# A first unit of weights in two transfers, two first tiles side by side, matmuls on zeros, and all first squares on ScalarE

## The chip, the cores and the metric

The kernel is one program that runs on all 8 cores of one Trainium2 chip, each core with its own slice of the tokens and without any exchange between them. The time is the device time of the slowest core in microseconds (us). Cores 0 to 3 are one die, cores 4 to 7 the other. Each core has TensorE (matmul, called PE in the profile; its weight loads are PEld), VectorE (DVE), ScalarE (ACT), GpSimd (POOL) and SyncE (SP), which here only issues transfers.

## What is computed

One step of a two-layer decoder trunk on 512 prompt tokens and 8 samples of 8 tokens. Only its first operation matters here:

```python
def rmsnorm(x, g):
    xf = x.astype(jnp.float32)
    y = xf * lax.rsqrt(jnp.mean(xf * xf, axis=-1, keepdims=True) + NORM_EPS)
    return (y * g.astype(jnp.float32)).astype(x.dtype)

def swiglu(h, w_gu, w_down):
    g, u = jnp.split(h @ w_gu, 2, axis=-1)
    return (jax.nn.silu(g) * u) @ w_down

x = x + 0.5 * swiglu(rmsnorm(x, ffn1_norm[layer]), ffn1_w_gu[layer], ffn1_w_down[layer])
```

Behind it follow a Mamba-2 mixer, a second SwiGLU, the projection of keys and values, and the second layer with windowed attention and two more SwiGLUs. The model width is 1024, the hidden width 2816, everything is float32.

## The kernel before, in words

Each core holds 512 token columns. The activations `x` lie in SBUF as 8 k-tiles of 128 features by 512 tokens. Every float32 product is made of three matmuls in the faster type fp32r: a value is split into a high part (ScalarE's copy into fp32r) and a low part (VectorE's difference), and high*high, high*low and low*high are added up in PSUM. A weight "unit" is 128 output features by 8 k-tiles, 512 KB; there are 345 of them, and TensorE goes through them in one fixed order. Unit n is loaded by SyncE into `wraw` (3 slots at this stage, `load(n)`, L456), its high part is made by ScalarE (`split_hi`, L907, into `whi`, 4 buffers), its low part by VectorE (`split_lo`, L1297, into `wlo`). A reload of a slot waits until the low part of the unit before it is made.

The start, which the change touches: SyncE issues unit 0 (L458), then the k-tiles of `x` (L460) with unit 1 behind k=2 and unit 2 behind k=5. ScalarE splits unit 0, then for each k makes the high part of x times the gain of the norm (`gained`, L911), with unit 1 behind k=3 and unit 2 behind k=7. VectorE follows it with the low parts (`gained_lo`, L1303). The order on each engine is the order in which the program writes it. TensorE's `gate_up("gu0", ...)` runs unit 0 (8 k-steps of 3 matmuls of 128x512 each, L486), waiting at each k for `xg_lo`, then unit 1, and then `norm` (L524): a matmul in plain float32 of ones against `sqsum`, which adds the squares over the partitions. The norm's factor is applied only when a tile leaves PSUM: ScalarE takes the root (`rms`, L915), VectorE the reciprocal (L1308), and then VectorE evicts tile 0 (L1325) and only then makes the low part of unit 4 (L1331). ScalarE makes the high part of unit 4 behind the root (L933).

The squares of x: k=0 and the even ones by ScalarE (L1268, L1270), the odd ones by GpSimd (L1875) as soon as their k-tile lands; VectorE adds them up in 7 steps (L1728). With 6 PSUM banks in rotation, unit 6 is the first that needs tile 0 evicted.

Of the kernel before, what the change touches and what calls it, by code (L numbers as in the profile page):

```python
# [19 lines left out]
F32 = mybir.dt.float32  # L20
F32R = mybir.dt.float32r
ALU = mybir.AluOpType
ACT = mybir.ActivationFunctionType

CORES = 8
P = 128
D_MODEL, D_FF = 1024, 2816
SEQ, DEC_BATCH, DEC_SEQ = 512, 8, 8
NK, NF = D_MODEL // P, D_FF // P
# [15 lines left out]
T = SEQ  # L45
# [52 lines left out]
BLOCK = 512  # L98
# [43 lines left out]
PLAN, TILE, WIDTH, BANKS, BEFORE, BLOCKS = plans()  # L142
# [6 lines left out]

SLOTS, ARENA_SLOTS, X_SLOTS, LAST_SLOTS = 3, 7, 7, 4  # L150
ARENA_FROM, X_FROM, LAST_FROM = PLAN["out"] + 9, PLAN["gu1"] + 6, PLAN["gu2"] + 17
ALL_SLOTS = SLOTS + ARENA_SLOTS + X_SLOTS + LAST_SLOTS


# [57 lines left out]
def build(nc, w, x_in, params, consts, att_consts, dt_params, dt_mask, conv_state, ssm_state_t, cache_kt, cache_v, cache_head,  # L212
          cache_kv, final_gain, y_out, ssm_out, conv_out, kv_out, kv_kept_out, cum_rows):
    with ExitStack() as ctx:

        sb = Map(nc, SBUF_BASE)
        x = sb("x", [P, NK, T])
        xhl = sb("xhl", [P, 2, NK, T], F32R)
        xhi, xlo = xhl[:, 0], xhl[:, 1]
        wraw = [sb(f"wraw{s}", [P, UNIT * P]) for s in range(SLOTS)]  # L220
        whi = [sb(f"whi{s}", [P, UNIT * P], F32R) for s in range(NSPLIT)]
        wlo = [sb(f"wlo{s}", [P, UNIT * P], F32R) for s in range(NSPLIT)]
# [6 lines left out]
        sq = sb("sq", [P, CBUF])  # L229
# [10 lines left out]
        firstsq = nc.alloc_sbuf_tensor_at("firstsq", [P, NK - 1, T], F32, offset=ffn.at - 4 * (NK - 1) * T)  # L240
# [80 lines left out]
        where_late = Map(nc, SBUF_BASE + 4 * NK * T)  # L321
        wraw += [where_late(f"wraw{s}", [P, UNIT * P]) for s in range(SLOTS + ARENA_SLOTS + X_SLOTS, ALL_SLOTS)]
        assert where_late.at <= SBUF_BASE + 4 * NK * (T + 3 * NL)
# [26 lines left out]
        bank = [psum[:, b, :] for b in range(8)]  # L350

        def tile_of(m, c0=0, c1=T):
            return bank[BANKS[m]][:, c0:c1]
# [5 lines left out]
        def sem(name):  # L359
            return ctx.enter_context(nc.semaphore(name))  # L360

        raw_loaded = [sem(f"raw_loaded{s}") for s in range(ALL_SLOTS)]
        weights_hi, units_done, evicted = sem("weights_hi"), sem("units_done"), sem("evicted")
        weights_lo, weights_lo_pool = sem("weights_lo"), sem("weights_lo_pool")
        x_loaded = [sem(f"x_loaded{k}") for k in range(NK)]
        prm_loaded, cst_loaded, eps_set = sem("prm_loaded"), sem("cst_loaded"), sem("eps_set")
        xg_hi, xg_lo = sem("xg_hi"), sem("xg_lo")
        squared, sumsq, norm_sum, rms_ready, rstd_ready = (sem(v) for v in ("squared", "sumsq", "norm_sum", "rms_ready", "rstd_ready"))
        first_squared = [sem(v) for v in ("first_squared_even", "first_squared_odd")]
        silu_ready, h_ready, h_hi, h_lo = sem("silu_ready"), sem("h_ready"), sem("h_hi"), sem("h_lo")  # L370
        hB_lo, side_kept, side_added, half_added = (sem(v) for v in ("hB_lo", "side_kept", "side_added", "half_added"))

# [47 lines left out]
        def lo_done(n):  # L420

            return weights_lo_pool if n in POOL_LO else weights_lo, LO_COUNT[n]
# [14 lines left out]
        @block.sync  # L437
        def _(sp):
            def load(n):
                if SLOT_BEFORE[n] is not None:  # L440

                    sp.wait_ge(*lo_done(SLOT_BEFORE[n]))
                elif n == NEW_ARENA:

                    sp.wait_ge(y_step, 4 * NX)
                elif n == NEW_X:

                    sp.wait_ge(units_done, PLAN["gu1"])
                    sp.wait_ge(evicted, TILE["gu1"])
                elif n == NEW_LAST:  # L450

                    sp.wait_ge(units_done, PLAN["gu2"])
                    sp.wait_ge(xc_lo, NK)
                    sp.wait_ge(xt_made, 2)
                cols = slice(0, WIDTH[n] * P)
                sp.dma_start(wraw[SLOT[n]][:, cols], w[n, :, cols]).then_inc(raw_loaded[SLOT[n]], 16)  # L456

            load(0)  # L458
            for k in range(NK):
                sp.dma_start(x[:, k, :], x_in[:, k, :]).then_inc(x_loaded[k], 16)  # L460
                if k in (2, 5):
                    load(1 if k == 2 else 2)
            for n in range(3, PLAN["end"]):
                load(n)
            for h in range(2):
                cols = slice(h * BLOCK, (h + 1) * BLOCK)
                sp.wait_ge(y_ready, h + 1)
                sp.dma_start(y_out[:, cols], yt[0:NO, cols]).then_inc(y_stored, 16)
            sp.wait_ge(y_stored, 32)
# [3 lines left out]
        def _(pe):  # L473
# [39 lines left out]
            x_parts = cols_of(xhi, xlo)  # L513
            late_parts = cols_of(xhl_late[:, 0], xhl_late[:, 1], LATE)
            ALL = ((0, T),)
# [3 lines left out]
            def norm(e, c0):  # L519
# [3 lines left out]
                    pe.wait_ge(cst_loaded, 16)  # L523
                pe.matmul(bank[NORM_BANK][:, c0:T], cst[:, C_ONES:C_ONES + P], sqsum[:, c0:T], start=True, stop=True).then_inc(norm_sum, 1)  # L524

            def gate_up(ph, wide, c0):
                n, m = PLAN[ph], TILE[ph]
                for i in range(2 * NF):
                    k_wait = (xg_lo, NK * XSPLIT[ph]) if i == 0 else None
                    if wide:  # L530
                        wide_unit(n + i, m + i, 0, xhl_late, LATE, True, True, k_wait=k_wait)
                    else:
                        split_unit(n + i, m + i, 0, x_parts, ALL, True, True, k_wait=k_wait)
                    if i == 1:
                        norm(NORM[ph], c0)

            def down(ph, wide):
# [359 lines left out]
        def _(act):  # L897
            act.dma_start(prm[:], params).then_inc(prm_loaded, 16)

            def split_hi(n):  # L900
                if n >= PLAN["end"]:
                    return
                act.wait_ge(raw_loaded[SLOT[n]], 16 * LOAD[n])
                if n >= NSPLIT:
                    act.wait_ge(units_done, n - NSPLIT + 1)
                cols = slice(0, WIDTH[n] * P)
                act.activation(whi[n % NSPLIT][:, cols], wraw[SLOT[n]][:, cols], ACT.Copy).then_inc(weights_hi, 1)  # L907
# [347 lines left out]
                split_hi(n + 3)  # L1255
                token_square(e, 1)

            split_hi(0)
            act.wait_ge(prm_loaded, 16)
            act.wait_ge(eps_set, 1)  # L1260
            for k in range(NK):
                act.wait_ge(x_loaded[k], 16)
                gained(k, G_FFN1, 0)
                if k == 4:
                    act.dma_start(cst[:], consts).then_inc(cst_loaded, 16)
                if k in (3, 7):
                    split_hi(1 if k == 3 else 2)
            act.activation(sqsum[:, 0:T], x[:, 0, :], ACT.Square).then_inc(sumsq, 1)  # L1268
            for k in range(2, NK, 2):
                act.activation(firstsq[:, k - 1, :], x[:, k, :], ACT.Square).then_inc(first_squared[0], 1)  # L1270
            split_hi(3)
            gate_up("gu0", 0, 0, hAhi)
            residual("down0", 3, G_MIX, 0)
# [17 lines left out]
        def _(dve):  # L1291
            def split_lo(n):
                if n >= PLAN["end"] or n in POOL_LO:
                    return
                dve.wait_ge(weights_hi, n + 1)
                cols = slice(0, WIDTH[n] * P)
                dve.tensor_tensor(wlo[n % NSPLIT][:, cols], wraw[SLOT[n]][:, cols], whi[n % NSPLIT][:, cols].bitcast(F32),  # L1297
                                  ALU.subtract).then_inc(weights_lo, 1)
# [414 lines left out]
                turned_lo(e, G_FFN2 + NK, 0)  # L1713
                split_lo(n + 3)

            split_lo(0)
            dve.wait_ge(prm_loaded, 16)
            conv_params = prm[:, G_CONVB:NPARAM]
            dve.tensor_scalar(conv_params, conv_params, 0.5, None, ALU.mult).then_inc(conv_prm, 1)
            for k in range(NK):  # L1720
                gained_lo(k, G_FFN1, 0, 0)
                if k in (3, 7):
                    split_lo(1 if k == 3 else 2)
            for k in range(1, NK):

                dve.wait_ge(first_squared[k % 2], (k + 1) // 2)
                dve.wait_ge(sumsq, k)
                dve.tensor_tensor(sqsum[:, 0:T], sqsum[:, 0:T], firstsq[:, k - 1, :], ALU.add).then_inc(sumsq, 1)  # L1728
            split_lo(3)
# [16 lines left out]
            for h in range(2):  # L1746
                cols = slice(h * BLOCK, (h + 1) * BLOCK)
# [5 lines left out]
        def _(pool):  # L1753
            def split_lo(n):
                if n in POOL_LO:
                    pool.wait_ge(weights_hi, n + 1)
                    for half in range(2):
                        cols = slice(half * BLOCK, (half + 1) * BLOCK)
                        done = pool.tensor_tensor(wlo[n % NSPLIT][:, cols], wraw[SLOT[n]][:, cols],  # L1759
                                                  whi[n % NSPLIT][:, cols].bitcast(F32), ALU.subtract)  # L1760
                    done.then_inc(weights_lo_pool, 1)
# [101 lines left out]
            def attention_inputs():  # L1863
# [5 lines left out]
                pool.dma_start(VT[:, 2, :], cache_v).then_inc(att_loaded, 16)  # L1869
                pool.dma_start(Chead[:], cache_head).then_inc(att_loaded, 16)  # L1870

            pool.memset(eps[:], EPS).then_inc(eps_set, 1)
            for k in range(1, NK, 2):
                pool.wait_ge(x_loaded[k], 16)
                pool.tensor_tensor(firstsq[:, k - 1, :], x[:, k, :], x[:, k, :], ALU.mult).then_inc(first_squared[1], 1)  # L1875
            pool.dma_start(kv_kept_out, cache_kv).then_inc(cache_moved, 16)
            squares(1, TILE["down0"], 0)
            mixer()
# [231 lines left out]
```

## Time and profile before

| | us |
|---|---|
| median of 3 runs | 1102.98 (1102.2 to 1103.7) |
| the profiled execution | 1105.65 |
| span of its slowest core (core 4) | 1103.8 |
| spans of the other cores | 1094.9 to 1098.9 |
| TensorE busy in core 4 | 1053.7 (95%) |
| VectorE, ScalarE, GpSimd busy | 787.5, 601.2, 269.5 |

The span is the time from the first to the last instruction of a core. All times in a timeline are counted from it. TensorE is the busy engine from its first matmul to the end; the first of 40 equal slices of the page (27.6 us each) is the one in which its busy share is low (0.5), and of the chain that ended last 73% is TensorE.

### The profile page before, as it was taken

To read this page: it belongs to the slowest core of one execution; us is meant where nothing else is said; L and a number is where in the kernel's file an instruction comes from. 1 tells how busy PE (TensorE), PEld (TensorE's weight loads), DVE (VectorE), ACT (ScalarE), POOL (GpSimd) and SP (SyncE) were. 2 spreads that over 40 slices of the span, in tenths; PEclk is the share of its full clock that TensorE was granted. 3 is DMA by queue.
4 is the path that set the end of the run, shared out by engine and by line. 5 is a ranking of instruction groups with operands and counts; after the bars stand their busy time and mean duration, and the time that the engine had idled before them with its cause. 6 is when DMAs were issued, how large, how long until landed. Compare 5 with 4: busy or idle time off the path is not lost.

```text
span 1103.8 us, 15485 instructions; the slowest of 8 cores (1094.9 to 1103.8 us)
## 1 busy us (share of the span) xinstructions
PE 1053.7 (95%) x5681; PEld 864.2 (78%) x5681; DVE 787.5 (71%) x1336; ACT 601.2 (54%) x990; POOL 269.5 (24%) x267
## 2 busy tenths in 40 slices
PE   5999999999999999899999988999999999898997
PEld 3888888888888788788787888999999666565664
DVE  6644444443344488799999977988778999857996
ACT  5423332222222255556575755776656888868875
POOL 2000000000122221246655635222123910540000
PEclk9999999999999998999999999999999999989999
DMA  7422222232323254433333258997675999987990
GB/s 225 132 98 96 96 96 96 96 91 87 105 91 91 80 168 130 93 92 93 109 102 110 84 168 266 324 333 270 212 235 173 318 340 326 328 299 249 327 319 11
DMA packets 53266, 192.01 MB, mean 174 GB/s; under 512 B 6208, under 2 KB 6368, under 8 KB 52920
## 3 DMA queue, kind: packets, MB, share of 16 engines
q1 hardware_dynamic: 51000, 181.20, 50.8%
q0 software_dynamic: 1904, 9.35, 3.3%
q8 instruction: 45, 0.74, 0.3%
q10 hardware_dynamic: 288, 0.49, 0.2%
q14 instruction: 29, 0.24, 0.1%
HBM read 188.37 MB, written 3.13 MB: 174 GB/s over the span
## 4 chain that ended last, share of the span: by engine, by line
PE 73%; DVE 13%; ACT 5%; DMA 5%; issue 4%; SPq 1%; DVEq 0%; ACTq 0%
PE psum L486 37%; PE psum L723 16%; PE psum L504 11%; PE psum L505 5%; DMA wraw<-w 3%; DVE wlo L1297 2%; DVE cacc L1383 2%; ACT whi L907 2%; DMA x<-x_in 1%; DVE yd L1482 1%; PE psum L839 1%; PE psum L600 1%; DVE xdd L1438 1%; DVE hends L1473 1%; PE psum L613 1%
## 5 line engine op out<-in xcount | busy, mean ns | idle before, releaser
L907 ACT ACTIVATE whi<-wraw 128x1024 fp32r<-128x1024 f32 (+1 forms) x345 | 358.2, 1046 | 310.7 <-PE psum L486 240.5
L1297 DVE TENSOR_TENSOR wlo<-wraw,whi 128x1024 fp32r<-128x1024 f32 (+1 forms) x306 | 374.2, 1236 | 111.1 <-ACT whi L907 107.9
L486 PE MATMUL psum<-xhl,whi 128*128 128x512 f32 (+1 forms) x1104 | 341.6, 392 | 14.7 <-DVE xhl L1303 12.4
L486 PEld LDWEIGHTS psum<-xhl,whi 128*128 128x128 f32 x1104 | 206.2, 192 | 57.2 <-issue 14.6
L486 PE MATMUL psum<-xhl,wlo 128*128 128x512 f32 (+1 forms) x552 | 213.9, 388 | 0.0
L1759 POOL TENSOR_TENSOR wlo<-wraw,whi 128x512 fp32r<-128x512 f32 x78 | 101.9, 1335 | 86.9 <-ACT whi L907 86.8
L486 PEld LDWEIGHTS psum<-xhl,wlo 128*128 128x128 f32 x552 | 105.8, 192 | 21.1
L504 PE MATMUL psum<-xhl_late,whi 128*128 128x400 f32 x352 | 104.0, 365 | 1.1 <-DVE xhl_late L1303 1.1
L505 PE MATMUL psum<-xhl_late,wlo 128*128 128x200 f32 x352 | 89.7, 255 | 0.0
L723 PE MATMUL psum<-whi,xchi 128*72 128x512 f32 (+1 forms) x200 | 76.5, 382 | 3.6 <-DVE xclo L1620 3.3
L723 PE MATMUL psum<-wlo,xchi 128*72 128x512 f32 (+1 forms) x200 | 75.6, 378 | 0.0
L723 PE MATMUL psum<-whi,xclo 128*72 128x512 f32 (+1 forms) x200 | 75.5, 377 | 0.0
L486 PE MATMUL psum<-hAhi,wlo 128*128 128x512 f32 x176 | 69.5, 395 | 0.0
L486 PE MATMUL psum<-hAhi,whi 128*128 128x512 f32 x176 | 69.5, 395 | 0.0
L486 PE MATMUL psum<-hAlo,whi 128*128 128x512 f32 x176 | 69.5, 395 | 0.0
L504 PEld LDWEIGHTS psum<-xhl_late,whi 128*128 128x128 f32 x352 | 66.1, 188 | 1.5 <-DVE xhl_late L1303 1.3
L505 PEld LDWEIGHTS psum<-xhl_late,wlo 128*128 128x128 f32 x352 | 67.3, 191 | 0.0
L1771 POOL TENSOR_TENSOR sqsum<-x 128x512 f32<-128x512 f32 x1 | 1.0, 1031 | 253.0 <-DVE x L1357 253.0
L1383 DVE SCALAR_TENSOR_TENSOR cacc<-cbuf,prm,cacc 128x521 f32<-128x521 f32 (+1 forms) x72 | 56.7, 788 | 4.3 <-ACT cacc L959 2.1
L1325 DVE TENSOR_TENSOR up<-psum,rstd 128x512 f32<-128x512 f32 x22 | 15.2, 691 | 61.8 <-PE psum L486 61.7
L504 PE MATMUL psum<-hBhl,whi 128*128 128x400 f32 x176 | 51.8, 363 | 0.0
L1325 DVE TENSOR_TENSOR silu<-psum,rstd 128x512 f32<-128x512 f32 x22 | 15.2, 691 | 44.3 <-PE psum L486 44.2
(281 smaller groups left out, 1810.1 us busy)
## 6 DMA issues: line engine op xcount, KB each, us to landing
wraw<-w SPq DMA_DIRECT2D x329, 512.0 KB, 7.8
wraw<-w SPq DMA_DIRECT2D x16, 384.0 KB, 3.4
A<-cum_rows POOLq DMA_DIRECT2D x16, 200.0 KB, 5.0
x<-x_in SPq DMA_DIRECT2D x8, 256.0 KB, 9.3
hends<-ssm_state_t POOLq DMA_DIRECT2D x1, 2048.0 KB, 13.0
ssm<-hends POOLq DMA_DIRECT2D x1, 2048.0 KB, 16.0
kv_kept<-cache_kv POOLq DMA_DIRECT2D x1, 480.0 KB, 4.8
cst<-consts ACTq DMA_DIRECT2D x1, 370.5 KB, 6.7
```

The source lines that it names most:

```text
L486: done = pe.matmul(tile_of(m, c0, c1), wt[s][:, k * P:(k + 1) * P], rhs[r](UNIT * a + k, c0, c1), start=first and k == 0 and i == 0, stop= ...
L504: pe.matmul(wide(m, 0, 2), whi[s][:, k * P:(k + 1) * P], rhs[:, :, UNIT * a + k, own], start=first and k == 0, stop=False)
L505: done = pe.matmul(wide(m), wlo[s][:, k * P:(k + 1) * P], rhs[:, 0, UNIT * a + k, own], start=False, stop=last and k == WIDTH[n] - 1)
L600: done = pe.transpose(out, xs[p % 2][:, c:c + length], ident)
L613: pe.matmul(bank[5][:, 0:P], Btm[rows, g, i, :], xdd[rows, i, :], start=i == FAR_TILES[0], stop=i == FAR_TILES[-1])
L723: done = pe.matmul(bank[bank_of][0:NO, 0:cols], src[m][:, k, :], wt[s][:, kk * cols:(kk + 1) * cols], start=k == 0 and j == 0, stop=k == k ...
L839: done = pe.matmul(bank[bank_of][0:NO, 0:BLOCK], src[m][:, k, :], wt[n % NSPLIT][:, kk * BLOCK:(kk + 1) * BLOCK], start=k == 0 and j == 0, ...
L907: act.activation(whi[n % NSPLIT][:, cols], wraw[SLOT[n]][:, cols], ACT.Copy).then_inc(weights_hi, 1)
L1297: dve.tensor_tensor(wlo[n % NSPLIT][:, cols], wraw[SLOT[n]][:, cols], whi[n % NSPLIT][:, cols].bitcast(F32), ALU.subtract).then_inc(weight ...
L1325: dve.tensor_tensor(out[:, c0:T], acc, rstd[:, c0:T], ALU.mult).then_inc(side_added if f else evicted, 1)
L1383: dve.scalar_tensor_tensor(cacc[ci % 2][:, i0:CLEN], cbuf[ci % 2][:, i0 + tap:CLEN + tap], prm[:, G_CONVW + CONV * c + tap:G_CONVW + CONV ...
L1759: done = pool.tensor_tensor(wlo[n % NSPLIT][:, cols], wraw[SLOT[n]][:, cols], whi[n % NSPLIT][:, cols].bitcast(F32), ALU.subtract)
```

## The change

The first transfer holds only the first half of unit 0 (k-tiles 0 to 3), then come x k=0, the second half of unit 0, x k=1, unit 1, x k=2 to 7, unit 2. ScalarE and VectorE split the two halves of unit 0 apart and unit 1 behind k=1. TensorE multiplies zeros 5 times in plain float32 into a bank that nothing reads, then runs k=0 to 3 of unit 0, k=0 to 3 of unit 1, and then k=4 to 7 with both units at each k. The norm's matmul moves from behind unit 1 to behind unit 2. ScalarE makes all 8 squares, behind the high part of unit 2; GpSimd makes none and sets the zeros instead.

```diff
+IDLE_MATMULS = 5
@@ SyncE
-                cols = slice(0, WIDTH[n] * P)
+                cols = slice(BLOCK if n == 0 else 0, WIDTH[n] * P)
                 sp.dma_start(wraw[SLOT[n]][:, cols], w[n, :, cols]).then_inc(raw_loaded[SLOT[n]], 16)
-            load(0)
+            sp.dma_start(wraw[0][:, 0:BLOCK], w[0, :, 0:BLOCK]).then_inc(first_raw, 16)
             for k in range(NK):
                 sp.dma_start(x[:, k, :], x_in[:, k, :]).then_inc(x_loaded[k], 16)
-                if k in (2, 5):
-                    load(1 if k == 2 else 2)
+                if k in (0, 1, 7):
+                    load((0, 1, 7).index(k))
@@ TensorE
+            def first_products(k):
+                for i, (wt, src) in enumerate(((whi, xhi), (whi, xlo), (wlo, xhi))):
+                    pe.matmul(tile_of(0), wt[0][:, k * P:(k + 1) * P], src[:, k, :], start=k == 0 and i == 0, stop=False)
+
             def gate_up(ph, wide, c0):
                 n, m = PLAN[ph], TILE[ph]
-                for i in range(2 * NF):
+                if ph == "gu0":
+                    pe.wait_ge(zeros_set, 1)
+                    for _ in range(IDLE_MATMULS):
+                        pe.matmul(bank[6], sq[:, 0:P], sq[:, 0:T], start=True, stop=True)
+                    pe.wait_ge(first_lo, 1)
+                    for k in range(NK // 2):
+                        pe.wait_ge(xg_lo, k + 1)
+                        first_products(k)
+                    for i, ks in ((1, range(4)), *((i, (k,)) for k in range(4, NK) for i in range(2))):
+                        if (i, ks[0]) == (0, 4):
+                            pe.wait_ge(*lo_done(0))
+                        split_unit(n + i, m + i, 0, x_parts, ALL, True, True, ks, (xg_lo, 0))
+                for i in range(2 if ph == "gu0" else 0, 2 * NF):
...
-                    if i == 1:
+                    if i == (2 if ph == "gu0" else 1):
                         norm(NORM[ph], c0)
@@ ScalarE
-            split_hi(0)
+            act.wait_ge(first_raw, 16)
+            act.activation(whi[0][:, 0:BLOCK], wraw[0][:, 0:BLOCK], ACT.Copy).then_inc(first_hi, 1)
...
-                if k in (3, 7):
-                    split_hi(1 if k == 3 else 2)
+                if k == 0:
+                    act.wait_ge(raw_loaded[0], 16)
+                    act.activation(whi[0][:, BLOCK:2 * BLOCK], wraw[0][:, BLOCK:2 * BLOCK], ACT.Copy).then_inc(weights_hi, 1)
+                if k in (1, 7):
+                    split_hi(1 if k == 1 else 2)
             act.activation(sqsum[:, 0:T], x[:, 0, :], ACT.Square).then_inc(sumsq, 1)
-            for k in range(2, NK, 2):
-                act.activation(firstsq[:, k - 1, :], x[:, k, :], ACT.Square).then_inc(first_squared[0], 1)
+            for k in range(1, NK):
+                act.activation(firstsq[:, k - 1, :], x[:, k, :], ACT.Square).then_inc(first_squared, 1)
@@ VectorE (the low parts in the same order as the high parts)
-            split_lo(0)
+            dve.wait_ge(first_hi, 1)
+            dve.tensor_tensor(wlo[0][:, 0:BLOCK], wraw[0][:, 0:BLOCK], whi[0][:, 0:BLOCK].bitcast(F32), ALU.subtract).then_inc(first_lo, 1)
...
-                if k in (3, 7):
-                    split_lo(1 if k == 3 else 2)
+                if k in (1, 7):
+                    split_lo(1 if k == 1 else 2)
@@ GpSimd
+            pool.memset(sq[:, 0:T], 0.0).then_inc(zeros_set, 1)
             pool.memset(eps[:], EPS).then_inc(eps_set, 1)
-            for k in range(1, NK, 2):
-                pool.wait_ge(x_loaded[k], 16)
-                pool.tensor_tensor(firstsq[:, k - 1, :], x[:, k, :], x[:, k, :], ALU.mult).then_inc(first_squared[1], 1)
```

## Rows read from the trace of the kernel before

**Rows 1.** Span and mean granted TensorE clock of two cores.

```profile
core 2: 1097.4 us, clock 0.994
core 4: 1103.8 us, clock 0.985
```

**Rows 2.** Timeline of TensorE, core 4: start us, length us, engine, line, count, idle before.

```profile
11.21 1.19 PE L486 MATMUL psum<-xhl,whi 128*128 128x512 f32 x2 [11.21 <-DVE xhl L1303]
...
16.96 0.73 PE L486 MATMUL psum<-xhl,whi 128*128 128x512 f32 x2 [0.37 <-DVE xhl L1303]
...
20.93 0.62 PE L486 MATMUL psum<-xhl,whi 128*128 128x512 f32 x2
...
26.62 1.12 PE L524 MATMUL psum<-sqsum,cst 128*128 128x512 f32 x2
...
28.04 0.40 PE L486 MATMUL psum<-xhl,wlo 128*128 128x512 f32 x1
...
38.50 0.62 PE L486 MATMUL psum<-xhl,whi 128*128 128x512 f32 x2
```

**Rows 3.** Timeline of ScalarE, core 4.

```profile
7.17 1.06 ACT L907 ACTIVATE whi<-wraw 128x1024 fp32r<-128x1024 f32 x1 [4.70 <-DMA wraw<-w]
8.60 2.24 ACT L911 ACTIVATE xhl<-x,prm 128x512 fp32r<-128x512 f32 x3 [0.38 <-DMA x<-x_in]
12.54 0.72 ACT L911 ACTIVATE xhl<-x,prm 128x512 fp32r<-128x512 f32 x1 [1.70 <-DMA x<-x_in]
...
19.85 1.66 ACT L1270 ACTIVATE firstsq<-x 128x512 f32<-128x512 f32 x3
```

**Rows 4.** Timeline of SyncE's queue, core 4: the issue of unit 1.

```profile
2.61 0.61 SPq L456 DMA_DIRECT2D wraw<-w  x1
```

**Rows 5.** Line L456 from 2 to 3.3 us, core 4: that issue's time to landing.

```profile
DMA to landing us min/median/max: 9.3/9.3/9.3
```

**Rows 6.** Timeline of VectorE, core 4.

```profile
8.26 1.22 DVE L1297 TENSOR_TENSOR wlo<-wraw,whi 128x1024 fp32r<-128x1024 f32 x1 [8.26 <-ACT whi L907]
...
9.53 2.86 DVE L1303 SCALAR_TENSOR_TENSOR xhl<-x,prm,xhl 128x512 fp32r<-128x512 f32 x3
...
21.10 5.46 DVE L1728 TENSOR_TENSOR sqsum<-sqsum,firstsq 128x512 f32<-128x512 f32 x7
26.48 1.22 DVE L1297 TENSOR_TENSOR wlo<-wraw,whi 128x1024 fp32r<-128x1024 f32 x1
28.50 3.35 DVE L1308 RECIPROCAL rstd<-rstd 128x512 f32<-128x512 f32 x1 [0.80 <-ACT rstd L915]
...
32.50 1.22 DVE L1297 TENSOR_TENSOR wlo<-wraw,whi 128x1024 fp32r<-128x1024 f32 x1
```

**Rows 7.** All eight low parts of x, core 4: duration ns min/median/max.

```profile
L1303 DVE SCALAR_TENSOR_TENSOR xhl<-x,prm,xhl x8: 736/810/1534, 9.5 to 19.3; 128x512 fp32r<-128x512 f32 x8
```

**Rows 8.** Timeline of GpSimd, core 4: the first of its four squares.

```profile
9.48 1.04 POOL L1875 TENSOR_TENSOR firstsq<-x 128x512 f32<-128x512 f32 x1 [8.64 <-DMA x<-x_in]
```

**Rows 9.** Timeline of TensorE, core 1.

```profile
14.54 0.74 PE L486 MATMUL psum<-xhl,whi 128*128 128x512 f32 x2
...
17.18 0.74 PE L486 MATMUL psum<-xhl,whi 128*128 128x512 f32 x2 [1.67 <-DVE xhl L1303]
```

**Rows 10.** Stretches of core 1: stretch, length, PE busy, PEclk, DMA share, GB/s.

```profile
14.40:17.80 3.40, 1.73 (x7) 1.00 1.01 302
17.80:21.20 3.40, 3.40 (x10) 0.51 0.98 330
21.20:26.00 4.80, 4.80 (x23) 0.99 0.50 134
```

**Rows 11.** The same stretch late in the kernel, first core 4, then core 2.

```profile
960.00:984.00 24.00, 22.07 (x174) 0.79 1.01 339
...
960.00:984.00 24.00, 19.51 (x189) 1.00 1.01 347
```

More of the change, by code:

```diff
@@ L368, in build @@
         squared, sumsq, norm_sum, rms_ready, rstd_ready = (sem(v) for v in ("squared", "sumsq", "norm_sum", "rms_ready", "rstd_ready"))
-        first_squared = [sem(v) for v in ("first_squared_even", "first_squared_odd")]
+        first_squared, zeros_set = sem("first_squared"), sem("zeros_set")
+        first_raw, first_hi, first_lo = (sem(v) for v in ("first_raw", "first_hi", "first_lo"))
         silu_ready, h_ready, h_hi, h_lo = sem("silu_ready"), sem("h_ready"), sem("h_hi"), sem("h_lo")
@@ L1721, in _ @@
                 gained_lo(k, G_FFN1, 0, 0)
-                if k in (3, 7):
-                    split_lo(1 if k == 3 else 2)
+                if k == 0:
+                    dve.wait_ge(weights_hi, 1)
+                    dve.tensor_tensor(wlo[0][:, BLOCK:2 * BLOCK], wraw[0][:, BLOCK:2 * BLOCK], whi[0][:, BLOCK:2 * BLOCK].bitcast(F32),
+                                      ALU.subtract).then_inc(weights_lo, 1)
+                if k in (1, 7):
+                    split_lo(1 if k == 1 else 2)
             for k in range(1, NK):
-                dve.wait_ge(first_squared[k % 2], (k + 1) // 2)
+                dve.wait_ge(first_squared, k)
                 dve.wait_ge(sumsq, k)
```

## Prediction

> **What bounds the kernel now.** I read the spans of the cores first. They lie between 1094.9 and 1103.8 us, and core 4 is the slowest [rows 1]; all sums below are made on it. The page then shows TensorE busy for 95% of the span and its only poor slice at the start, so I read the timelines of the first 40 us, engine by engine. What the reader is to see there is one number, the start of unit 4 on TensorE at 38.50 us [rows 2]. From there on the changed kernel runs the same instructions in the same order, and every transfer waits on work of its own core, so whatever is won or lost up to unit 4 is moved along to the end.
>
> The 38.50 us are made up so. TensorE starts at 11.21, when the low part of x k=0 is made [rows 2]. Two matmuls take 1.19 us there and 0.73 us at 16.96 [rows 2]: TensorE begins on the lower of its two clock levels, 1.2 GHz, and is on 2.4 GHz from 16.96 on (the granted clock is not recorded as low before its first change, so the lengths are what tells it). It waits three times for the low parts of x and starts unit 1 at 20.93. Then come the norm's matmul at 26.62, unit 2, unit 3 and unit 4. The third matmul of unit 2 starts at 28.04, which is normally 0.45 us behind the first, so the norm's matmul holds TensorE for 0.97 us, and a k-step at 2.4 GHz is (38.50 - 27.59) / 16 = 0.68 us [rows 2].
>
> **Part 1: order of the transfers and split of unit 0.** Unit 0 lands at 7.1 us before, x k=0 at 8.6 [rows 3]. Put 256 KB of weights first and x k=0 behind them, and x k=0 stands where the end of unit 0 stood, at 7.1. High part 0.72, low part about 0.75 [rows 3, 7], hand-over 0.15: TensorE can start k=0 near 9.1 instead of 11.21, if the gains (a transfer of ScalarE's) have landed too. That is 2.1 us, but it is not the gain, since k=2 is now late. Unit 1 stands ahead of x k=2 in all three queues of work: SyncE's, ScalarE's and VectorE's. It was issued at 2.61 and landed 9.3 us later, at 11.9 [rows 4, 5], with x k=0 to 2 ahead of it; now x k=2 is behind, and it lands between the 10.1 at which x k=2 was taken up by ScalarE (8.60 + 2.24 - 0.72) and 11.9 [rows 3]. I take the middle, 11.0. Its high part needs 1.06 [rows 3], its low part 1.14 (8.26 to the next instruction at 9.40, which the 1.22 of the row overlaps) [rows 6], the low part of x k=2 0.75 and the hand-over 0.15. So k=2 starts at 14.1, bounds 13.2 and 15.0. The low parts of k=3 to 7 follow each 0.7 to 0.8 us, and each k feeds one or two k-steps of 0.68; ScalarE took x k=3 up at 12.54 [rows 3], so none of them is late. From 14.1 on TensorE has 14 of its 16 k-steps left and never waits: 14 x 0.68 = 9.5 us, the end of unit 1 at 23.6 if the clock is 2.4 GHz. Before, it ended at 20.93 + 8 x 0.68 = 26.4. That would be 2.8 us.
>
> **Part 2: the matmuls on zeros and the clock.** No row shows a matmul ahead of the data. Five float32 matmuls at 0.97 us [rows 2] are 4.9 us at 2.4 GHz and 9.7 at 1.2. They start near 1.4 us (a clearing by GpSimd stands ahead; its cost lies between 0.1 and the 1.04 us of a product of this size [rows 8]), and the clock rose within 5.4 us of nearly unbroken work before [rows 2], so they end near 8.5, bounds 6.3 and 11.1. Even the late end costs nothing, since k=2 is not there before 14.1. So k=0 and k=1 run at 2.4 GHz, which is worth nothing by itself, for TensorE waits behind them anyway. What counts is the level at 14.1. From 8.5 to 14.1 TensorE works two k-steps, 1.4 us of 5.6. On core 1 it worked 1.73 us of 3.40 around a pause of 1.67 us, and the granted clock then went from 1.00 to 0.51, for 3.4 us of unbroken work [rows 9, 10]. The new stretch is much emptier, so I expect the fall there. Unbroken work from 14.1 on then starts at 1.2 GHz. The rows for how long give 3.4 us (core 1) [rows 10] and up to 5.4 us (core 4, 11.21 to 16.59, where the idle time before 16.96 begins) [rows 2]. Half of it is lost: 1.7 to 2.7 us, I take 2.2. No fall at all is the bound below, 0; a fall that comes just ahead of 14.1 with two such stretches, 6.8 us, is the bound above, 3.4. The end of unit 1 is then 23.6 + 2.2 = 25.8, against 26.4: 0.6 us of the 2.8 is left.
>
> **Part 3: the norm behind unit 2.** Its matmul moves from 26.62 to 25.8 + 8 x 0.68 = 31.3. The squares are no longer a limit: the last of VectorE's 7 sums ended near 26.5 (21.10 + 5.46) and TensorE waited for it [rows 6]; ScalarE's four more squares at 0.55 [rows 3] put its last near 23.5, VectorE's last sum near 25.3, covered by unit 2 to 31.3. Without that cover (the norm behind unit 1) they would cost nothing either. But another chain loses its cover. Behind the norm stand ScalarE's root, VectorE's reciprocal of 3.35 us, the eviction of tile 0 and only then the low part of unit 4. Before, that ended at 32.50 + 1.22 = 33.7, which is 7.1 us behind the start of the norm's matmul, 7.2 with the hand-over [rows 2, 6], and unit 4 was not due before 38.50. Now only unit 3 lies between: unit 4 is due 0.97 + 8 x 0.68 = 6.4 us behind the norm. So a wait of 0.8 us is new. ScalarE's high part of unit 4 is inside the same chain. Unit 5's low part comes 2.5 us behind unit 4's, one unit of 5.4 us later due, so there is no second wait, and unit 6, the first that needs a bank back, is far off.
>
> **Part 4: squares off GpSimd.** One low part of x took 1534 ns, the shortest 736 [rows 7]; the long one starts at 9.53, GpSimd's first square at 9.48 [rows 6, 8]. So the square held VectorE up by 0.8 us on the way to TensorE's first matmul. With it gone each low part is 0.7 to 0.75, which is what I used above. The Trainium skill (SBUF — State Buffer, section "Who interferes with whom") says that a VectorE instruction with two SBUF inputs and a GpSimd instruction that reads SBUF block each other whole; by that rule all four squares of 1.04 us could be given back, 4.2 us of VectorE's time, where the rows show 0.8 for the one on the path. In the new order either value ends ahead of k=2's wait for unit 1, so the sum is the same by both.
>
> **The sum.** New start of unit 4: 14.1 + 9.5 + 2.2 (clock) + 5.4 (unit 2) + 7.2 (norm to unit 4) = 38.4 to 38.5, against 38.50. The change wins 2.8 us of order, gives 2.2 back to the clock and 0.8 to the norm's chain, and wins the 0.2 us that TensorE waited for the sums: nothing in sum. The profiled execution took 1105.65, the median of the runs is 1102.98; a difference of 0 leaves the median at 1103.0.
>
> **Rivals.**
> A, the forecast: 1103.0. The clock falls in the sparse stretch.
> B, the clock stays at 2.4 GHz, for which speaks that core 4 spent 3.97 us on 4 k-steps from 16.96 to 20.93, so 1.2 us of it idle, and kept the level [rows 2], and against it that this was 31% idle and the new stretch is 75%. Then unit 4 starts 2.2 us earlier, 1100.8; with unit 1 landing at the early bound 0.9 less, 1099.9.
> C, slower: the fall comes late in the sparse stretch, so that TensorE stays at 1.2 GHz until nearly 21 us: 3.4 instead of 2.2, and unit 1 landing at its late bound adds 0.9, in all 2.1 us, 1105.1. It decides from the point where the lower level outlasts 18.5 us (14.1 + 4.4, twice the 2.2 taken).
> D, the start doesn't show: the time is that of the slowest of 8 cores, and which one that is, is set late. Core 4 has a mean granted clock of 0.79 from 960 to 984 us, core 2 one of 1.00 [rows 11], 0.21 x 24 = 5 us, more than all of the above. Then 1103.0 as well.
>
> **How the numbers follow.** A 0.50, B 0.18, C 0.12, D 0.20. A measurement of this kernel can tell about 0.2%, 2.2 us, from no change. Faster by more than that: half of B (it lies at the bound) and a tenth of A and D for the clock's chance, 0.17. Slower by more: half of C and a tenth less of A and D, 0.12. Within: 0.71. The range has 2.7 us below (B with some scatter) and 2.3 above (C): 1100.3 to 1105.3; the runs before spread by 1.5 alone.
>
> **What would show it.** Right: k=2 of unit 0 starting near 14, a granted clock of 0.50 somewhere between 10 and 20 us on most cores, the norm's matmul near 31, and a wait of 0.8 us for the low part of unit 4, which starts near 38.5. Wrong: a clock that stays at 1.00 from 9 us on (B), unit 1 landing outside 10.1 to 11.9, matmuls on zeros that outlast 14 us, or any new wait of TensorE between unit 4 and the end.

## The result and the profile after

The changed kernel is slower. Its median is 1106.91 us (22 runs) against 1103.88 us for the kernel before (22 runs of the same sessions); the ratio is 1.0027, with a 95% interval of 1.0019 to 1.0036, so some 3 us. The forecast was no change (1103.0, at most 1105.3); it stood on a median of 1102.98 from 3 runs of the kernel before, so 0.9 of the 3.9 us between forecast and measurement is the other measurement of that kernel. The ratios use the fast runs alone, since in some executions the cores of a die run some per cent longer at a lower granted clock.

The slowest core of the profiled execution is core 6, span 1105.1 us; core 4, on which the prediction was summed, has 1103.5. First the page's busy times:

```profile
PE 1061.1 (96%) x5691; PEld 868.1 (79%) x5691; DVE 785.0 (71%) x1337; ACT 604.0 (55%) x995; POOL 266.4 (24%) x264
```

TensorE is busy 7 us longer here than on core 4 before, and 6.0 us of that are the matmuls on zeros; it says nothing yet on the loss. The loss is in the timeline of the start. TensorE on core 6 of the changed kernel (start us, length us, line, count, idle before; L539 are the zeros, L531 the first two units):

```profile
1.32 5.97 PE L539 MATMUL psum<-sq 128*128 128x512 f32 x10 [1.32 <-POOL sq L1901]
7.15 0.70 PE L531 MATMUL psum<-xhl,whi 128*128 128x512 f32 x2
...
13.17 1.22 PE L531 MATMUL psum<-xhl,whi 128*128 128x512 f32 x2 [5.08 <-DVE xhl L1327]
...
16.00 1.22 PE L531 MATMUL psum<-xhl,whi 128*128 128x512 f32 x2 [1.19 <-DVE xhl L1327]
...
33.56 1.02 PE L527 MATMUL psum<-sqsum,cst 128*128 128x512 f32 x2
...
40.69 0.70 PE L489 MATMUL psum<-xhl,whi 128*128 128x512 f32 x2 [0.63 <-DVE wlo L1321]
```

They answer to [rows 2]. k=0 starts at 7.15, earlier than the 9.1 forecast. But k=1 waits 5.08 us, k=2 starts at 16.00 instead of 14.1, the norm's matmul at 33.56, and the last line is unit 4: it waits 0.63 us for its low part and starts at 40.69. On core 4, k=2 and unit 4 are

```profile
17.32 1.22 PE L531 MATMUL psum<-xhl,whi 128*128 128x512 f32 x2 [1.13 <-DVE xhl L1327]
...
42.32 0.70 PE L489 MATMUL psum<-xhl,whi 128*128 128x512 f32 x2 [0.63 <-DVE wlo L1321]
```

against 38.50 for unit 4 before. The median over the 8 cores is 38.0 before and 40.77 after: 2.8 us, nearly all of the 3 us measured. So the loss is made before unit 4 and carried along, as the prediction's frame said.

Why is k=1 late? ScalarE on the same core, which answers to [rows 3] (bracket: idle time and who ended it):

```profile
5.50 0.72 ACT L931 ACTIVATE xhl<-x,prm 128x512 fp32r<-128x512 f32 x1 [0.67 <-DMA x<-x_in]
10.96 0.63 ACT L1289 ACTIVATE whi<-wraw 128x512 fp32r<-128x512 f32 x1 [4.74 <-DMA wraw<-w]
...
12.97 1.06 ACT L927 ACTIVATE whi<-wraw 128x1024 fp32r<-128x1024 f32 x1 [0.64 <-DMA wraw<-w]
```

It waits 4.74 us for a transfer, the second half of unit 0 (2.2 to 4.7 us on the 8 cores), and takes up unit 1 at 12.97, where 11.0 was assumed with 11.9 as its late end. On core 4:

```profile
14.29 1.06 ACT L927 ACTIVATE whi<-wraw 128x1024 fp32r<-128x1024 f32 x1 [0.58 <-DMA wraw<-w]
```

The transfers themselves are late. What runs beside them shows in GpSimd's timeline:

```profile
0.74 0.53 POOL L1901 MEMSET sq<- 128x512 f32 x1 [0.29 <-POOLq L2110]
1.20 0.10 POOL L1902 MEMSET eps<- 128x1 f32 x1
1.34 0.69 POOL L1903 DMA_DIRECT2D kv_kept<-cache_kv  x1
```

The copy of the kept rows of the cache (`kv_kept<-cache_kv`, 480 KB from memory to memory) is issued at 1.34 us. In the program text it stands behind GpSimd's squares, and before the change it was issued at 18.78 on core 4, because the last square waited for x k=7:

```profile
18.78 0.74 POOL L1876 DMA_DIRECT2D kv_kept<-cache_kv  x1
```

With the squares moved to ScalarE nothing holds it any more. The queues of core 6 in the first 12 us of the changed kernel (packets, MB, share of the 16 engines' time; q1 are the loads of x and weights, q0 GpSimd's):

```profile
DMA packets 961, 2.30 MB, mean 192 GB/s; under 512 B 112, under 2 KB 240, under 8 KB 945
...
q1 hardware_dynamic: 785, 1.70, 54.2%
q0 software_dynamic: 32, 0.49, 25.5%
```

The same core in the kernel before, where q0 has no line yet:

```profile
DMA packets 1285, 2.78 MB, mean 232 GB/s; under 512 B 136, under 2 KB 264, under 8 KB 1285
...
q1 hardware_dynamic: 1141, 2.68, 76.3%
```

The loads moved 0.98 MB less in 12 us, twice what the copy moved; in the medians over the 8 cores it is 1.68 MB against 2.49, so 0.81 MB less. The engines of core 6 spent 25.5% of their time on the copy, 3.1 us of 12, the most of the 8 cores (21.0% the least).

And the clock: stretches of the same core (stretch, length, PE busy, granted clock, DMA share, GB/s), which answer to [rows 10]:

```profile
11.00:14.40 3.40, 1.23 (x3) 0.50 1.00 243
14.40:21.20 6.80, 5.61 (x13) 0.50 1.00 333
21.20:26.00 4.80, 4.80 (x22) 0.99 0.63 230
```

It was on 1.2 GHz for 10.2 us, and on all 8 cores for 6.8 or 10.2 us, starting between 11.0 and 14.2.

### The profile page after: what moved, and what is told of

It reads as the page before. It is cut to its first block, busy times and chain, and to the rows that moved or that the text cites. A ratio compares the mean times of both kernels' runs of the same rounds, so it can differ in the third digit from the quotient of the medians.

```text
span 1105.1 us, 15510 instructions; the slowest of 8 cores (1095.9 to 1105.1 us)
## 1 busy us (share of the span) xinstructions
PE 1061.1 (96%) x5691; PEld 868.1 (79%) x5691; DVE 785.0 (71%) x1337; ACT 604.0 (55%) x995; POOL 266.4 (24%) x264
## 4 chain that ended last, share of the span: by engine, by line
PE 75%; DVE 12%; ACT 5%; DMA 5%; issue 3%; SPq 0%; DVEq 0%; ACTq 0%
PE psum L489 38%; PE psum L743 16%; PE psum L507 11%; PE psum L508 5%; DMA wraw<-w 4%; DVE wlo L1321 2%; DVE cacc L1407 2%; ACT whi L927 2%; PE psum L859 1%; PE psum L633 1%; PE psum L620 1%; DVE yd L1506 1%; PE psum L847 1%; DVE yhl L1530 1%; DVE xdd L1462 1%
## 5 line engine op out<-in xcount | busy, mean ns | idle before, releaser
L489 PE MATMUL psum<-xhl,whi 128*128 128x512 f32 (+1 forms) x1096 | 337.7, 391 | 3.3 <-DVE wlo L1321 3.3
```

Source lines behind the costliest of these rows:

```text
L489: done = pe.matmul(tile_of(m, c0, c1), wt[s][:, k * P:(k + 1) * P], rhs[r](UNIT * a + k, c0, c1), start=first and k == 0 and i == 0, stop= ...
```

## The experiments

Two main theories, stated ahead of the first runs. T: the copy of the kept rows, freed by the move of the squares, is what costs the 3 us. K: the clock costs them and the copy is hidden. Beside them N, the wait of unit 4 behind the norm; Z, what the zeros are worth; and the squares themselves. All ratios are to the kernel before, with 95% intervals; the changed kernel has 22 runs, no_zeros 6, the others 11 or 12. "Unit 4" is the median over the 8 cores of the start of unit 4 in one profiled execution.

| kernel | ratio | interval | unit 4, us |
|---|---|---|---|
| before | 1 | | 38.00 |
| changed | 1.0027 | 1.0019 to 1.0036 | 40.77 |
| kv_late | 0.9998 | 0.9989 to 1.0007 | 37.46 |
| before_kv_early | 1.0022 | 1.0011 to 1.0033 | 41.31 |
| kv_quarter | 1.0004 | 0.9992 to 1.0015 | 38.77 |
| pool_squares | 0.9998 | 0.9988 to 1.0008 | 38.12 |
| norm_back | 1.0019 | 1.0008 to 1.0030 | 39.99 |
| no_zeros | 1.0029 | 1.0016 to 1.0041 | 40.62 |
| zeros_before | 0.9994 | 0.9985 to 1.0004 | 38.66 |
| kvl_norm | 0.9995 | 0.9983 to 1.0008 | 37.04 |
| kvl_warm | 0.9986 | 0.9973 to 0.9999 | 35.92 |
| kvl_norm_warm | 0.9993 | 0.9979 to 1.0007 | 36.96 |

**The copy held back in the changed kernel (kv_late).**

```diff
+            pool.wait_ge(x_loaded[NK - 1], 16)
             pool.dma_start(kv_kept_out, cache_kv).then_inc(cache_moved, 16)
```

> The changed kernel, with GpSimd waiting for x k=7 before it issues the copy of the kept cache rows (kv_kept, 480 KB), as late as before the change. Theory T (transfer): the copy, issued at 1.35 us instead of 18.8, runs among the first loads and puts unit 1 and with it k=2 of TensorE some 3 us late; without it unit 1 is split from near 11 us, TensorE's k=2 starts near 14 and the time falls by 2.5 to 3.5 us from the changed kernel, to that of the kernel before within 1 us. Rival K (clock): the extra time is the clock falling in the sparse stretch, and the copy is hidden; then less than 1 us is won and k=2 stays near 16 us.

0.9998: one line takes the whole loss away. The queues of core 6 in its first 12 us:

```profile
q1 hardware_dynamic: 1173, 2.42, 76.8%
q10 hardware_dynamic: 144, 0.11, 3.7%
```

No q0 line stands between them. ScalarE takes up the second half of unit 0 at 6.31 instead of 10.96, and unit 1 at 11.07 instead of 12.97 (medians of the 8 cores for unit 1: 9.96 instead of 13.24):

```profile
6.31 0.63 ACT L1289 ACTIVATE whi<-wraw 128x512 fp32r<-128x512 f32 x1
...
11.07 1.06 ACT L927 ACTIVATE whi<-wraw 128x1024 fp32r<-128x1024 f32 x1 [0.67 <-DMA wraw<-w]
```

On core 6 that is the 11.0 of the prediction, but core 6 is the latest of the eight: on core 4, on which the prediction was summed, unit 1 is taken up at 9.92, ahead of the early bound of 10.1. TensorE's k=2 starts at 14.11 on core 6 (12.95 on core 4), and unit 4's wait is still 0.63 (last line):

```profile
11.24 0.74 PE L531 MATMUL psum<-xhl,whi 128*128 128x512 f32 x2 [1.84 <-DVE xhl L1327]
...
14.11 1.22 PE L531 MATMUL psum<-xhl,whi 128*128 128x512 f32 x2 [1.89 <-DVE xhl L1327]
...
37.84 0.70 PE L489 MATMUL psum<-xhl,whi 128*128 128x512 f32 x2 [0.63 <-DVE wlo L1321]
```

Theory T holds. K falls as the cause of the loss: the granted clock still falls on all 8 cores, for 3.4 us on 7 of them, and the time is that of before. But the copy acts through the clock too. In the mean of the 8 cores it puts k=2 2.9 us later and unit 4 3.4 us; the 0.5 us between them arise behind k=2, where the lower level lasts some 5.3 us with the early copy and 3.6 with the late one.

**The copy put first in the kernel before (before_kv_early).**

```diff
             pool.memset(eps[:], EPS).then_inc(eps_set, 1)
+            pool.dma_start(kv_kept_out, cache_kv).then_inc(cache_moved, 16)
             for k in range(1, NK, 2):
...
-            pool.dma_start(kv_kept_out, cache_kv).then_inc(cache_moved, 16)
```

> The kernel before with one edit: GpSimd issues the copy of the kept cache rows first, ahead of its squares. Theory T (transfer): the loads land 1.7 us later at least (480 KB at the 290 GB/s of this stretch), unit 1 starts later on TensorE and the kernel is 1.5 to 3 us slower than before. Rival K (clock): no change, within 0.5 us.

1.0022: the same loss without any other part of the change. Its unit 4 comes 3.3 us later than before. ScalarE on core 4 takes up x k=1 at 12.18 and x k=3 at 15.52; before, x k=3 was at 12.54 [rows 3]:

```profile
12.18 1.37 ACT L911 ACTIVATE xhl<-x,prm 128x512 fp32r<-128x512 f32 x2 [2.18 <-DMA x<-x_in]
15.52 0.72 ACT L911 ACTIVATE xhl<-x,prm 128x512 fp32r<-128x512 f32 x1 [1.97 <-DMA x<-x_in]
```

**A quarter of the copy early (kv_quarter).**

```diff
-            pool.dma_start(kv_kept_out, cache_kv).then_inc(cache_moved, 16)
+            pool.dma_start(kv_kept_out[:, :, 0:30], cache_kv[:, :, 0:30]).then_inc(cache_moved, 16)
+            pool.wait_ge(x_loaded[NK - 1], 16)
+            pool.dma_start(kv_kept_out[:, :, 30:], cache_kv[:, :, 30:]).then_inc(cache_moved, 16)
...
-            pool.wait_ge(cache_moved, 16)
+            pool.wait_ge(cache_moved, 32)
```

> The changed kernel with the copy of the kept rows in two parts: a quarter of its rows (120 KB) at 1.35 us as in the change, the rest behind x k=7. Theory T (transfer, by its size): a quarter of the 3 us comes back, the time is 0.7 to 0.8 us above the late copy alone, about 1.0005 of before. Rival F (a fixed cost of an early transfer by GpSimd, whatever its size): the loss is 2 to 3 us as in the changed kernel, about 1.0025 of before.

1.0004, up to 1.0015: a fixed cost of an early transfer, which asked for 1.0025, is out. The cost goes by size; whether strictly in proportion is not settled by an interval of this width (unit 4 is 1.3 us later than with the late copy, a quarter of 3.3 would be 0.8). The early quarter was again 32 packets, each a quarter as large, so a cost per packet is out with it, and the size of the copy and that of its packets are not told apart.

**The odd squares back on GpSimd (pool_squares).**

```diff
-            for k in range(1, NK):
-                act.activation(firstsq[:, k - 1, :], x[:, k, :], ACT.Square).then_inc(first_squared, 1)
+            for k in range(2, NK, 2):
+                act.activation(firstsq[:, k - 1, :], x[:, k, :], ACT.Square).then_inc(first_squared[0], 1)
...
+            for k in range(1, NK, 2):
+                pool.wait_ge(x_loaded[k], 16)
+                pool.tensor_tensor(firstsq[:, k - 1, :], x[:, k, :], x[:, k, :], ALU.mult).then_inc(first_squared[1], 1)
             pool.dma_start(kv_kept_out, cache_kv).then_inc(cache_moved, 16)
```

> The changed kernel with the odd squares back on GpSimd, and so the copy of the kept rows behind them, as before the change. Theory T (transfer): as with the late copy alone the time falls by some 3 us from the changed kernel, to about 1.000 of before; the squares block some of VectorE's low parts of x for 0.8 us, which costs 0 to 0.5 us against the late copy alone since TensorE's k=2 waits for unit 1. Rival S (the port): they delay the low part of unit 1 by 0.7 us and all behind it.

0.9998, the same as with the wait alone. The copy is late again because it stands behind the squares, as before the change. What the squares do to VectorE's low parts of x shows in their durations (ns min/median/max) on core 6, first with the squares on GpSimd:

```profile
L1327 DVE SCALAR_TENSOR_TENSOR xhl<-x,prm,xhl x8: 737/814/1529, 7.3 to 18.0; 128x512 fp32r<-128x512 f32 x8
```

and with all squares on ScalarE (kv_late):

```profile
L1327 DVE SCALAR_TENSOR_TENSOR xhl<-x,prm,xhl x8: 746/746/751, 6.4 to 16.6; 128x512 fp32r<-128x512 f32 x8
```

The six low parts behind unit 1's, again on core 6, first with the squares on GpSimd, then kv_late:

```profile
12.34 6.41 DVE L1327 SCALAR_TENSOR_TENSOR xhl<-x,prm,xhl 128x512 fp32r<-128x512 f32 x6
...
13.31 4.06 DVE L1327 SCALAR_TENSOR_TENSOR xhl<-x,prm,xhl 128x512 fp32r<-128x512 f32 x6
```

So the move does take the delay away. On five cores (0, 2, 3, 5, 6) the first of the six, k=2, was one of those held: on core 6 TensorE started k=2 1.58 us behind its start, with the squares on ScalarE 0.80 us. There the square of k=3 was on the path. In the medians k=2 is 0.8 us later than in kv_late and unit 4 0.7 us, part of it with a longer lower clock (6.8 us on four cores against one). Rival S named the low part of unit 1, which was not held. In the time no difference from kv_late can be measured.

**The norm back behind unit 1 (norm_back).**

```diff
-                    if i == (2 if ph == "gu0" else 1):
+                    if ph != "gu0" and i == 1:
                         norm(NORM[ph], c0)
...
+                if ph == "gu0":
+                    norm(NORM[ph], c0)
                 for i in range(2 if ph == "gu0" else 0, 2 * NF):
```

> The changed kernel with the norm's matmul back behind units 0 and 1. The wait of 0.6 to 0.8 us for the low part of unit 4 goes. Theory N (norm's chain): 0.6 us faster than the changed kernel. Rival: the sums of squares (VectorE's last near 28 us in the changed kernel) are now late, TensorE waits 0 to 1 us for them at the norm, and nothing is won.

1.0019 against 1.0027: the difference lies inside both intervals. Whether it gains anything in time is open. The profile shows the wait at unit 4 gone and unit 4 0.8 us earlier, with waits for the sums of up to 0.6 us at the norm on four cores.

**The zeros left out (no_zeros).**

```diff
-                    pe.wait_ge(zeros_set, 1)
-                    for _ in range(IDLE_MATMULS):
-                        pe.matmul(bank[6], sq[:, 0:P], sq[:, 0:T], start=True, stop=True)
```

> The changed kernel without the matmuls on zeros. Theory Z (they are wasted): TensorE's k=0 and k=1 run at 1.2 GHz, k=2 waits for unit 1 all the same, the clock rises as late as with them, and the time is the same within 0.5 us. Rival: they do raise the clock earlier for the unbroken work and leaving them out costs 1 to 2 us.

1.0029 against 1.0027, and unit 4 at 40.62 against 40.77: nothing that the five matmuls bring in the changed kernel can be measured, as theory Z had it. The intervals leave room for about 1 us.

**Only the zeros added to the kernel before (zeros_before).**

```diff
+                if ph == "gu0":
+                    pe.wait_ge(zeros_set, 1)
+                    for _ in range(5):
+                        pe.matmul(bank[6], sq[:, 0:P], sq[:, 0:T], start=True, stop=True)
```

> The kernel before with only the 5 matmuls on zeros added. Theory Z: TensorE runs k=0 to 3 at 2.4 GHz, then waits for x k=4 and k=6, which land as late as before; with more idle time between, the clock falls on some cores and unit 1 runs cold, so the time is the same or up to 1.5 us slower. Rival: 4 k-steps at 0.68 instead of 1.3 us bring 1 us or more (0.999 of before).

0.9994, 0.9985 to 1.0004: not to be told from no change. The granted clock fell on 7 of 8 cores, starting between 11.8 and 17.4 us; in the kernel before it fell on core 1 alone.

**Late copy, and the norm behind unit 1 (kvl_norm).** The edits of kv_late and norm_back together.

> The late copy (GpSimd waits for x k=7 first) and the norm's matmul back behind units 0 and 1. On all cores of the run with the late copy alone, TensorE waits 0.63 us at unit 4 for its low part. Theory N (norm's chain): that wait goes and unit 4 starts 0.6 us earlier, near 36.8 on the median core instead of 37.5, if the sums of squares are there when unit 1 ends (about 25). Rival: they are not (VectorE's last sum ends near 26), TensorE waits about 1 us there, and the time is that of the late copy alone, 0.9998 of before.

0.9995, not separable from kv_late. Unit 4 is 0.4 us earlier in the median; on three cores TensorE waited up to 0.79 us for the sums.

**Late copy, and zeros in the pauses (kvl_warm).**

```diff
                         first_products(k)
+                        for _ in range((1, 2, 0, 0)[k]):
+                            pe.matmul(bank[6], sq[:, 0:P], sq[:, 0:T], start=True, stop=True)
```

> The late copy, and 3 more matmuls on zeros in the pauses of TensorE: one behind k=0 and two behind k=1 of unit 0. Theory K (clock): with them the granted clock does not fall between 11 and 15 us (it fell to 0.50 for 3.4 us or more on all 8 cores of the run with the late copy alone), and unit 4 starts 1.7 us earlier or more. Rival: it falls in spite of them, or they hold up the products by as much as the clock gives; then no change within 0.5 us.

0.9986, 0.9973 to 0.9999: the lowest ratio of all, and the only one whose interval lies below 1, by very little and one of eleven. The interval overlaps that of the late copy alone. TensorE on core 0 of it (L545 are the added zeros):

```profile
9.31 1.02 PE L545 MATMUL psum<-sq 128*128 128x512 f32 x2
10.59 0.73 PE L531 MATMUL psum<-xhl,whi 128*128 128x512 f32 x2 [0.26 <-DVE xhl L1329]
...
11.39 1.88 PE L545 MATMUL psum<-sq 128*128 128x512 f32 x4
13.70 0.74 PE L531 MATMUL psum<-xhl,whi 128*128 128x512 f32 x2 [0.43 <-DVE xhl L1329]
```

and the granted clock of that core:

```profile
7.20:12.00 4.80, 4.54 (x14) 1.00 0.94 299
12.00:16.00 4.00, 3.57 (x13) 1.00 0.99 354
16.00:24.00 8.00, 8.00 (x37) 1.00 0.91 255
```

On 7 of 8 cores the clock does not fall, and unit 4 is 1.5 us earlier than with the late copy alone, where 1.7 was expected.

**All three (kvl_norm_warm).**

> Late copy, norm behind unit 1 and 3 more matmuls on zeros, all together. If theories N and K hold and add up, unit 4 starts 2.3 us ahead of the late copy alone and the time is about 0.998 of before. If the sums of squares are the next limit (VectorE's last sum near 26, unit 1's end near 23.5), TensorE waits some 2 us for them at the norm and about 1 us is left of the gain of the clock.

0.9993, not separable from the two kernels it combines; in the profile the gains don't add up (unit 4 at 36.96, with kvl_warm 35.92). With the norm behind unit 1 TensorE is there before the sums of squares. Core 6:

```profile
25.45 1.13 PE L527 MATMUL psum<-sqsum,cst 128*128 128x512 f32 x2 [2.49 <-DVE sqsum L1761]
```

On 7 of 8 cores it waited 0.9 to 2.7 us there, more than the 0.63 that the norm behind unit 2 costs at unit 4. By the start of unit 4, though not by a measured time, the change's place for the norm is the better one once the clock is kept up.

## Why the prediction was wrong

**The step that failed** is in Part 1, "it lands between the 10.1 at which x k=2 was taken up by ScalarE and 11.9. I take the middle, 11.0". Unit 1 was taken up at 14.29 on core 4, on which the sum was made, and at 12.97 on core 6, outside the bounds. Behind it is an omission in Part 4: the squares were costed on GpSimd's port to VectorE's data, but not the instruction queued behind them. The change does not touch the line of the copy, and the copy still moved by 17 us, from 18.78 to 1.34. With the copy back in place the time is 0.9998 of before: the forecast of no change is what the change does without the copy. The prediction's "Unit 1 stands ahead of x k=2 in all three queues of work: SyncE's, ScalarE's and VectorE's" leaves out a fourth queue, GpSimd's.

On core 4 the terms add up so. k=2 starts at 17.32 instead of 14.1, 3.2 us late. The lower clock level lasts 5.9 us behind it, from 17.32 to 23.2, half of which is lost, 2.9 instead of 2.2. The norm's chain costs 0.63 instead of 0.8. That makes 3.7 of the 3.9 us by which unit 4 is behind the forecast of 38.4.

Without the copy the terms are not quite the forecast's either. With the late copy k=2 starts at 13.05 in the median, ahead of the early bound of 13.2, and unit 4 0.5 us ahead of that of the kernel before, while the time shows 0.2 us with 1 us of uncertainty.

**The frame held.** The start of unit 4 tells the time: 2.8 us in the profile, 3.0 in the ratio. In ten of the eleven kernels the two agree within 1 us; in zeros_before unit 4 is 0.7 us later than before and the time 0.7 us shorter, with 1 us of uncertainty. Rival D, that the slowest core's later stretches hide the start, did not hold: the 3 us came through.

**The norm's chain (Part 3)** was right in place, and near in size: 0.63 to 0.64 us on all 8 cores, forecast 0.8.

**The clock (Part 2)** fell where it was forecast, on all 8 cores. The cost was somewhat under-sized for the changed kernel: the low level lasted 6.8 or 10.2 us in all, and what counts, the part behind the start of k=2, was 3.6 to 6.4 us, 5.3 in the mean, where 4.4 was taken. With the late copy it was 3.6 us in the mean. That the five zeros bring nothing measurable by themselves is shown by no_zeros. Rival B, the clock kept up, did not happen; kvl_warm, which makes it happen, gives 1.5 us at unit 4 where the rival was priced at 2.2.

**Rival C** had the right sign and nearly the size (1105.1). What was to decide for it happened, the lower level outlasted 18.5 us on all 8 cores (19.2 to 23.2), and unit 1 landed late. But it holds unit 1 to 11.9 at the latest and has no cause for its lateness; the transfer that was let loose is not in it.

**The squares off GpSimd (Part 4).** The delay of a low part of x by 0.8 us goes: 1529 ns at most with the squares, 751 without. The Trainium skill (SBUF — State Buffer, "Who interferes with whom") says that a VectorE instruction with two SBUF inputs contends with a GpSimd instruction that reads SBUF. The trace agrees in kind: the six low parts of core 6 took 6.41 us beside the squares and 4.06 without, 0.8 us for each of three squares. The prediction's "In the new order either value ends ahead of k=2's wait for unit 1" was wrong on five of the eight cores of pool_squares, where the low part of k=2, behind unit 1's, was itself held by 0.8 us. At unit 4 it shows as 0.7 us in the medians, in the time not at all.

## What to carry to other kernels

When work is taken off an engine, read what stands behind it in that engine's queue. A transfer that was late only because it stood behind waiting work starts at once when the work is gone, and at this start, which lives on the order of its loads, 480 KB were worth 3 us; if its time matters, give it a wait of its own. As for matmuls on zeros, five ahead of the first product brought nothing that could be measured. Three more in the pauses behind k=0 and k=1 kept the granted clock up on 7 of 8 cores and unit 4 came 1.5 us earlier; that the time falls with it is likely but not settled (0.9986 against 0.9998, with overlapping intervals).

## What was not expected of the hardware

The early copy took more from the loads than its own bytes. It moved 0.49 MB, and in the first 12 us the loads moved 0.81 MB less than before in the changed kernel and 0.77 MB less in before_kv_early (medians over the 8 cores: 2.49, 1.68 and 1.72 MB).

Nor is it simply the time of the DMA engines. In the changed kernel the 32 packets of the copy took 25.5% of the engines' time on core 6, 0.52% per 10 KB, where the loads took 54.2% for 1.70 MB, 0.32% per 10 KB. In before_kv_early the same copy on the same core took

```profile
q1 hardware_dynamic: 795, 1.99, 64.2%
q0 software_dynamic: 32, 0.49, 17.2%
```

which is 0.35% per 10 KB against 0.32% for the loads, and the loss was about the same (1.0022). On the 8 cores the copy took 21.0 to 25.5% in the changed kernel and 13.3 to 17.7% in before_kv_early.

On core 6 of the changed kernel the engines also stood idle or nearly so for about 1.5 us in the middle of it (the DMA row in 40 slices of 0.3 us each):

```profile
DMA  0000025688999999900000930993976999999998
```

In the same stretch of kv_late no such hole is seen, nor in before_kv_early, whose copy is as early (in this order):

```profile
DMA  0000012989997987899799786999997989899989
...
DMA  0000056968998899999994481576559999998989
```

So the hole needs more than the early copy, and the loss comes without it as well. What makes the hole, and why the loads give up more than the copy moves, stays open: no run takes the path from memory to memory, the queue and the size of the packets apart.
